# Two of forty expert tiles as plain fp32 products during the product-key search

### What is the reference?

```python
PEER_HEADS, PEER_NKEYS, PEER_EXPERTS, PEER_TOPK, PEER_DKEY = 8, 128, 128 * 128, 16, 256

qry = (h @ w_q).reshape(B, S, PEER_HEADS, PEER_DKEY)
s1 = jnp.einsum('bshd,hkd->bshk', qry[..., :half], sub1)   # and s2 with the other half and sub2
# top 16 of s1, top 16 of s2, top 16 of their 16 x 16 sums, softmax over these: gates and expert indices
# out = sum over the picked experts e of  gate_e * gelu(h . u_e) * v_e
```

### What does the change do?

Tiles 19 and 38 are no longer split. TensorE reads their weights straight from the ring and the unsplit normed input, and makes 8 plain fp32 matmuls for each. ScalarE, GpSimd (tile 19) and VectorE (tile 38) only count their semaphores on for them. The normed input, which stood in `memT` where the kept activations overwrite it, is written to `p_plain`, in a part of the arena that they leave alone. The loops over groups of six tiles on TensorE, ScalarE and GpSimd are cut in two, with the group that has tile 19 written out between them.

```diff
+PLAIN_ACTS = (19, 38)
...
         x_lo_at = cut.at
-        cut(DC, S)
+        p_plain = cut(DC, S)
...
+            def plain_act(i):
+
+                w = slot(S_PEER + i)
+                pe.wait_ge(gelu_done, i)
+                for c in range(DC):
+                    m = pe.matmul(bank[i % 2][:, 0:S], w[:, c * P:(c + 1) * P], p_plain[:, c, :],
+                                  start=c == 0, stop=c == DC - 1)
+                    if c == 0:
+                        m.then_inc(slot_begun, 1)
+                    if c == 1:
+                        m.then_inc(half_begun, 2)
+                m.then_inc(a_full, 1)
...
-            with pe.Fori(1, KEPT // 6) as it:
+            plain_turn = PLAIN_ACTS[0] // 6
+            with pe.Fori(1, plain_turn) as it:
+                for r in range(6):
+                    expert_act(r, r, it, 6)
+            for i in range(6 * plain_turn, 6 * plain_turn + 6):
+                if i in PLAIN_ACTS:
+                    plain_act(i)
+                else:
+                    expert_act(i, i, 0)
+            with pe.Fori(plain_turn + 1, KEPT // 6) as it:
                 for r in range(6):
                     expert_act(r, r, it, 6)
...
-                expert_act(i, i, 0)
+                if i in PLAIN_ACTS:
+                    plain_act(i)
+                else:
+                    expert_act(i, i, 0)
...
-                act.activation(u_hi[:, c, :], memT[:, c, :], ACT.Copy).then_inc(nhi_chunk, 1)
+                act.activation(u_hi[:, c, :], p_plain[:, c, :], ACT.Copy).then_inc(nhi_chunk, 1)
...
-            with act.Fori(0, KEPT // 6 - 1) as it:
+            def plain_high():
+
+                act.drain().then_inc(hi_ready, 2)
+
+            plain_turn = (PLAIN_ACTS[0] - 2) // 6
+            with act.Fori(0, plain_turn) as it:
+                for r in range(6):
+                    high_parts(r + 2, it, 6)
+                    gelu(r, it * 6, G[:, bass.ds(it * 6 + r, 1), :].rearrange("p a b -> p (a b)"))
+            for i in range(6 * plain_turn, 6 * plain_turn + 6):
+                if i + 2 in PLAIN_ACTS:
+                    plain_high()
+                else:
+                    high_parts(i + 2, 0)
+                gelu(i, 0, G[:, i, :])
+            with act.Fori(plain_turn + 1, KEPT // 6 - 1) as it:
...
             pool.wait_ge(lo_ready, PQ_HALVES)
-            with pool.Fori(0, POOL_LOWS // 6) as it:
+            plain_turn = PLAIN_ACTS[0] // 6
+            with pool.Fori(0, plain_turn) as it:
+                for r in range(6):
+                    for h in (2 * r, 2 * r + 1):
+                        low_half(S_PEER + r, h, it * 12 + PQ_HALVES)
+            for i in range(6 * plain_turn, 6 * plain_turn + 6):
+                if i in PLAIN_ACTS:
+                    pool.drain().then_inc(lo_ready, 2)
+                    continue
+                for h in (2 * i, 2 * i + 1):
+                    low_half(S_PEER + i, h, PQ_HALVES)
+            with pool.Fori(plain_turn + 1, POOL_LOWS // 6) as it:
...
             for c in range(DC):
-                normed(memT[:, c, :], xT[:, c, :], vec[:, V_GFFN + c:V_GFFN + c + 1], inv_rows, p_normed)
+                normed(p_plain[:, c, :], xT[:, c, :], vec[:, V_GFFN + c:V_GFFN + c + 1], inv_rows, p_normed)
...
             def low_ahead(h):
+                if h // 2 in PLAIN_ACTS:
+                    if h % 2 == 0:
+                        v.drain().then_inc(lo_ready, 2)
+                    return
                 rest_of_half(S_PEER + h // 2, h, PQ_HALVES)
```

More of the change, by code:

```diff
@@ L332, in build @@
         gsum = cut(2, 8)
+        assert cut.at <= x_lo_at
         assert cut.at <= NKEY * S
@@ L1594, in _ @@
             for i in range(KEPT // 6 * 6 - 6, KEPT):
-                split_half(S_PEER + i + 2, 2 * (i + 2), 0, PQ_HALVES)
+                if i + 2 not in PLAIN_ACTS:
+                    split_half(S_PEER + i + 2, 2 * (i + 2), 0, PQ_HALVES)
                 if i == EXP_AT:
@@ L1599, in _ @@
                                    ACT.Exp).then_inc(gate_exp, 1)
-                split_half(S_PEER + i + 2, 2 * (i + 2) + 1, 0, PQ_HALVES)
+                if i + 2 in PLAIN_ACTS:
+                    plain_high()
+                else:
+                    split_half(S_PEER + i + 2, 2 * (i + 2) + 1, 0, PQ_HALVES)
                 if i == TURN_AT:
@@ L2245, in _ @@
                 v.wait_ge(nhi_chunk, DC + c + 1)
-                v.tensor_tensor(u_lo[:, c, :], memT[:, c, :], u_hi[:, c, :], ALU.subtract).then_inc(nlo_chunk, 1)
+                v.tensor_tensor(u_lo[:, c, :], p_plain[:, c, :], u_hi[:, c, :], ALU.subtract).then_inc(nlo_chunk, 1)
             scale_query(1)
```

### Where does the old version spend its time?

How to read it: one execution, slowest core, us unless ns; L and a number is a source line. 1 busy time by engine, 2 the same in 40 slices (tenths; PEclk the granted TensorE clock), 3 DMA queues, 4 the chain that set the end, 5 groups by cost and what they waited for, 6 DMA issues and landing times.

```text
span 1960.1 us, 39764 instructions
## 1 busy us (share of the span) xinstructions
PE 1937.8 (99%) x13232; PEld 1787.7 (91%) x13232; DVE 1496.4 (76%) x3645; ACT 1140.9 (58%) x2375; POOL 231.9 (12%) x260
## 2 busy tenths in 40 slices
PE   9999999999999999999999999999999999999998
PEld 8779999999888899999989899999999989999997
DVE  6757798888778878888876478878886567787676
ACT  5544666998444444444466566754557566764444
POOL 1000496665000000000000000010000000010000
PEclk9999999999999999999999999999999999999999
DMA  8526555444775587777765533566665543355553
GB/s 302 186 97 223 201 178 168 140 146 136 252 254 196 199 310 285 288 285 282 258 218 182 191 109 112 170 234 247 248 231 175 184 169 111 119 181 184 182 184 105
DMA packets 109455, 388.23 MB, mean 198 GB/s; under 512 B 12160, under 2 KB 16528, under 8 KB 108304
## 3 DMA queue, kind: packets, MB, share of 16 engines
q1 hardware_dynamic: 95040, 335.40, 49.9%
q10 hardware_dynamic: 8096, 28.70, 4.2%
q0 software_dynamic: 6192, 22.55, 3.1%
HBM read 379.76 MB, written 6.82 MB: 197 GB/s over the span
## 4 chain that ended last, share of the span: by engine, by line
PE 89%; DVE 7%; ACT 1%; issue 1%; DVEq 1%; DMA 0%; ACTq 0%; SPq 0%
PE bank L742 15%; PE bank L750 15%; PE bank L747 15%; PE bank L988 8%; PE bank L991 8%; PE bank L994 8%; PE bank L1055 3%; PE bank L910 1%; PE bank L1244 1%; PE bank L1283 1%; PE bank L1200 1%; DVE arena L2268 1%; DVE arena L2261 1%; PE bank L1149 1%; PE bank L1146 1%
## 5 line engine op out<-in xcount | busy, mean ns | idle before, releaser
L1422 ACT ACTIVATE part_hi<-ring 128x512 fp32r<-128x512 f32 x1124 | 693.4, 626 | 395.3 <-PE bank L747 223.5
L2050 DVE TENSOR_TENSOR part_lo<-ring,part_hi 128x512 fp32r<-128x512 f32 (+1 forms) x764 | 506.0, 685 | 177.2 <-ACT part_hi L1422 166.1
L742 PE MATMUL bank<-u_hi,part_hi 128*128 128x256 f32 (+1 forms) x1888 | 546.1, 289 | 5.1 <-POOL part_lo L1960 3.6
L750 PE MATMUL bank<-u_hi,part_lo 128*128 128x256 f32 (+1 forms) x1888 | 530.2, 281 | 0.0
L747 PE MATMUL bank<-u_lo,part_hi 128*128 128x256 f32 x1808 | 506.6, 280 | 0.0
L742 PEld LDWEIGHTS bank<-u_hi,part_hi 128*128 128x128 f32 (+1 forms) x1888 | 355.0, 188 | 14.2 <-POOL part_lo L1960 4.8
L750 PEld LDWEIGHTS bank<-u_hi,part_lo 128*128 128x128 f32 (+1 forms) x1888 | 357.2, 189 | 0.0
L747 PEld LDWEIGHTS bank<-u_lo,part_hi 128*128 128x128 f32 x1808 | 339.9, 188 | 3.1
L988 PE MATMUL bank<-part_hi,w_hi 128*128 128x512 f32 x688 | 269.7, 392 | 0.5 <-DVE w_lo L2368 0.2
L991 PE MATMUL bank<-part_hi,w_lo 128*128 128x512 f32 x688 | 268.3, 390 | 0.0
L994 PE MATMUL bank<-part_lo,w_hi 128*128 128x512 f32 x688 | 268.0, 390 | 0.0
(11 more groups left out here) (332 smaller groups left out, 2985.3 us busy)
## 6 DMA issues: line engine op xcount, KB each, us to landing
ring<-stream_dram SPq DMA_DIRECT2D x606, 512.0 KB, 3.4
arena<-ada_dram ACTq DMA_DIRECT2D x54, 512.0 KB, 4.6
arena<-ada_dram POOLq DMA_DIRECT2D x42, 512.0 KB, 4.6
acts_kept<-act SPq DMA_DIRECT2D x32, 128.0 KB, 3.6
arena<-acts_kept SPq DMA_DIRECT2D x4, 1024.0 KB, 6.0
xT<-x_dram SPq DMA_DIRECT2D x4, 256.0 KB, 5.4
arena<-mem_dram SPq DMA_DIRECT2D x1, 1024.0 KB, 9.2
arena<-keys_dram SPq DMA_DIRECT2D x1, 1024.0 KB, 8.7
```

What stands on the lines that cost most here:

```text
L742: m = pe.matmul(o, hi, u(cc), start=first, stop=False)
L750: m = pe.matmul(o, lo, u(cc), start=False, stop=last)
L1422: act.activation(part_hi[:, h % 4, 0:width], ring[:, n % RING, (h % 2) * width:(h % 2 + 1) * width], ACT.Copy).then_inc(hi_ready, 1)
L2050: v.tensor_tensor(part_lo[:, h % 4, 0:width], ring[:, n % RING, (h % 2) * width:(h % 2 + 1) * width], part_hi[:, h % 4, 0:width], ALU.subt ...
```

### How long did it take before?

| | |
|---|---|
| median of 3 runs | 1961.12 us (1960.85 to 1961.12) |
| the profiled execution, its own time | 1961.81 us |
| span of the profile | 1960.1 us |
| busy TensorE / VectorE / ScalarE / GpSimd | 1937.8 / 1496.4 / 1140.9 / 231.9 us |
| granted TensorE clock | 0.999 |

### What happened to the run time?

The kernel needs nearly the same time, 0.2% more.

| | before | after |
|---|---|---|
| median of 16 runs | 1961.11 us (1960.82 to 1961.83) | 1964.68 us (1964.02 to 1966.69) |
| ratio | | 1.002, 95% interval 1.0013 to 1.0026 |
| profiled execution, its own time; span | 1961.81; 1960.1 us | 1965.82; 1964.1 us |
| ScalarE busy | 1140.9 us | 1131.6 us |
| granted TensorE clock | 0.999 | 0.997 |

The kernel became 3.6 us slower, above the predicted range of 1960.0 to 1963.8 us. No execution of the one reached into those of the other. The profiled execution of after lies 1.1 us above the median of its kernel, and that of before 0.7 us above its own, so terms read from these two traces are somewhat larger than the typical ones.

A forecast was written before the change was run, and what follows sets the result against it. VectorE's search was taken to bound the kernel up to tile 34, TensorE after it; 1961.1 + 0 (tile 19) + 0.7 (tile 38) = 1961.8 us, range 1960.0 to 1963.8.

The forecast's parts named there:

- VectorE's search sets the time up to tile 34, with spare on TensorE: Search, 219 to 324.2 us: VectorE's serial chain bounds; TensorE waits 3.6 us for GpSimd's low parts, 0.5 us for VectorE's.
- the 0.73 us of plain tile 19 fit into 4.1 us of waits: Tile 19, before 324 us: its extra 0.73 us on TensorE disappears in waits; GpSimd's relief buys nothing; counted 0.
- VectorE's end could move by a microsecond or two with GpSimd's phase: End of the search: a VectorE product took 3.36 or 2.29 us, so the chain could end a microsecond or two elsewhere.
- the forecast's way to a faster kernel: Second half of the search: GpSimd's shifted phase avoids VectorE, the search ends 2 us earlier, kernel 1959.8 us.
- plain tile 38 passes 0.7 us to the end: Tile 38, behind 324 us: TensorE waits for nobody there, so the longer plain tile adds its 0.73 us.

### Why was the prediction wrong?

**The main cause.** The change wrote one group of six tiles out between two loops. On ScalarE this removed 6 of 12 table loads of 1.28 us; TensorE was held up less, finished tile 33 at 322.2 instead of 324.7 us, and then idled 3.8 us in one piece until VectorE's search was over. Behind that wait the granted clock was 0.50 until 332.1 us: 28 passes took 6.1 us where the same 28 took 3.7 us before, 2.4 us in the profiled execution. ScalarE's loop cut alone, with no plain tile at all, took the kernel from 1961.16 to 1963.55 us, two thirds of the 3.6 us. Fourteen products that nobody reads, put into the gap, kept the clock at 1.00 and brought that variant back to 1962.03 us, and the changed kernel from 1964.68 to 1963.35 us. So by the medians the clock is worth 1.3 to 1.5 us, the largest single term that was isolated, and by the profiled executions of the changed kernel 2.7 us. The Trainium skill, "TensorE: Matmul & The Clock Gate", Part 1, says that the array's clock has two states and that it falls to 1.2 GHz according to how busy TensorE has lately been; the trace agrees, with 0.50 behind the wait of 3.8 us and 1.00 behind waits of up to 1.3 us.

**That VectorE's search sets the time up to tile 34, with spare on TensorE: right.** In both traces tile 34 waits for VectorE's low part. More than right: since TensorE's end of tile 33 is not on the path, coming early could gain nothing.

**That the 0.73 us of plain tile 19 fit into 4.1 us of waits, so that the term is 0: the step that failed.** It counted TensorE's idle time ahead of the meeting point as free, in whatever pieces it came, and it gave the cut of the loops no term at all. Before, the idle time came as four waits for GpSimd of at most 1.3 us and 0.5 us for VectorE. After, one piece of 3.8 us was left, and it cost clock. The cause of that piece is not in the plain tile: with the group written out and nothing plain it was 3.8 us as well. The prediction read only what the group computes, and not that a loop cut in two is other code: the table loads at each turn stood in ScalarE's timeline, at 258.41 and 260.96 us, and a wait of TensorE of 0.85 us, gone after the change, came right behind them, at 263.7 us. In place of 0, the stretch up to the transposes behind tile 36 grew by 3.2 us in the profiled executions: 2.4 us of slow clock and 0.8 us by which tile 34 began later.

**That VectorE's end could move by a microsecond or two with GpSimd's phase: right in kind.** From VectorE's first maximum to its low part for tile 34 the search took 104.9 us before, 105.4 us in all three traces in which the loop is cut and nothing is plain, and 106.0 us in all three in which tile 19 is plain. So 0.5 us go with the cut and 0.6 us with plain tile 19, 1.1 in all; tile 34 began only 0.8 us later, since in the profiled execution of after the search also began 0.3 us earlier (219.29 against 219.56 us). VectorE's four long products took 2.29, 3.35, 2.29 and 3.36 us before and 3.22, 3.38, 3.22 and 2.29 us after. The last of them did become shorter, as the forecast's way to a faster kernel had it (GpSimd out of VectorE's way late in the search), but two earlier ones lost more. The Trainium skill, "GPSIMD Engine Reference", Specifications, says that GpSimd shares its SBUF interfaces with VectorE and that VectorE's instructions with two SBUF inputs contend for them; the trace agrees, one low part of GpSimd taking 3.42 us before where the median is 1.30, while VectorE's reductions over the same 2048 elements took 2.29 us each time. No run holds GpSimd still during the search, so that it is this that moves the end is read from the traces and not tested.

**That plain tile 38 passes 0.7 us to the end: about right.** The tile takes 3.45 us against 2.83 us of a split one, 0.62 us. With tile 38 alone plain and the loops as before, the kernel took 1961.99 us, 0.86 us more than before, with an interval of the ratio that holds 1.

**The ledger of the profiled executions,** in us: VectorE's search, from its first maximum to its low part for tile 34; from the start of tile 34 to the transposes of the picks; how many passes in it ran at half the clock; from the transposes to the first product of the grid; the time of the execution.

| kernel | search | tile 34 to transposes | slow passes | transposes to grid | time |
|---|---|---|---|---|---|
| before | 104.9 | 8.9 | 0 | 12.3 | 1961.81 |
| tiles 19 and 38 plain (the change) | 106.0 | 11.3 | 28 | 13.2 | 1965.82 |
| the change, with fillers | 106.0 | 8.7 | 0 | 13.2 | 1963.10 |
| tile 19 alone plain, loops cut | 106.0 | 11.0 | 25 | 12.3 | 1964.74 |
| tile 38 alone plain, loops whole | 104.7 | 8.9 | 0 | 12.9 | 1962.09 |
| nothing plain, loops cut on three engines | 105.4 | 10.1 | 16 | 12.3 | 1963.84 |
| nothing plain, ScalarE's loop cut | 105.4 | 10.9 | 23 | 12.3 | 1963.86 |
| the same, with fillers | 105.4 | 8.7 | 0 | 12.3 | 1962.01 |

From before to after the first product of the grid moved from 346.37 to 350.49 us, 4.1 us: tile 34 later 0.8, the slow clock 2.4, and behind the transposes 0.9, which is tile 38 and a wait of 0.44 us for ScalarE's one-hots. From there to the end both traces take 1613.6 to 1613.7 us.

**What stays open.** With the clock kept up, the kernel with ScalarE's loop cut is still 0.9 us above before, and the changed kernel 2.2 us. For the changed kernel, 0.9 us (tile 34 later), 0.6 us (tile 38) and 0.4 us (one-hots) are seen, 1.9 in all; for the other, 0.5 us are seen. Both filled kernels also have TensorE's tiles 24 to 35 written out, which was not run alone. That the fillers give less in the median than in the profile fits with slow stretches of different length: they are 16 to 28 passes long in the table, behind the same wait of 3.8 us, and the mean granted clock of the whole execution differs between executions of one kernel. With ScalarE's loop cut it was 0.997 in four of ten (1963.75 to 1964.61 us) and 0.998 in six (1963.09 to 1963.64 us); with the fillers it was 0.999 in all ten. The changed kernel had 0.997 to 0.999 and spreads over 2.7 us where the one before spreads over 1.0. What sets the length is not shown. With the group written out on three engines the profiled execution lost 0.8 us behind the first product of the grid, and the cause is open. Tile 19 alone plain took 1964.75 us in the median, the same as both tiles, though its profiled execution is 1.1 us shorter; this is open too.

### What carries over to other kernels?

Idle time of TensorE that another engine's chain dictates was free here while it came in pieces of up to 1.3 us, and not as one piece of 3.8 us; nothing between the two was measured. When a change lets TensorE arrive early at a fixed meeting point, look at how long the single wait becomes, and at the granted clock behind it. If the meeting point can't be moved, a few products that nobody reads may be cheaper than the wait: here they took back 1.3 and 1.5 us. And whoever writes a loop out for one odd case should compare the instructions of every engine, since instructions that stand in no line of the source, here ScalarE's table loads, can go or come with the loop.

### What did the runs show of the hardware that was not expected?

- Behind a TensorE wait of 3.76 us, in a kernel that is 99% busy, the granted clock was 0.50 for 6.1 us of full work; behind waits of 1.25 and 1.26 us it was 1.00.
- The fall did not come at the same point, and the slow stretch was not equally long: with ScalarE's loop cut alone the windows already show 0.50 at 324 to 326 us, ahead of most of the work; with the group written out on three engines, and the same 3.8 us of waiting, they show 1.00 there and 0.63 and 0.52 in the next two. 23 passes ran slow in the one, 16 in the other.
- Cutting ScalarE's loop of five turns changed its table loads from 12 to 6 in the stretch (1283 ns each), and with six loads fewer the kernel was 2.4 us slower.
- VectorE's search got 0.5 us longer by a cut in ScalarE's loop alone, with its own code unchanged (104.9 to 105.4 us).
